# The sum of squares of the RMS norms: the eighth chunk joins GpSimd's additions, and TensorE sums over partitions once per token tile

**Trace summary.** The page is one execution under the profiler, slowest core; times in us unless marked ns, Lnnn a source line. Parts: engine busy times, 40 slices in busy tenths (PEclk is TensorE's granted clock), DMA queues, the critical chain, the costliest instruction groups (busy, mean ns, idle before and its releaser), DMA issues.

```text
span 3489.7 us, 47817 instructions; the slowest of 8 cores (3484.0 to 3489.7 us)
## 1 busy us (share of the span) xinstructions
PE 3258.0 (93%) x17256; PEld 1590.7 (46%) x17584; DVE 1411.1 (40%) x1851; ACT 1238.1 (35%) x1831; POOL 704.9 (20%) x815
## 2 busy tenths in 40 slices
PE   5999799999999989999989987999999998999998
PEld 2555234444455544444445542444445554444443
DVE  4544231111667772111364433311127777611116
ACT  4466431001566641100226655110026665311013
POOL 1100210000355560000230011100013556300003
PEclk9999999999999999999999999999999999999999
DMA  5111122121112123222101020321211122221212
GB/s 128 21 22 29 29 43 37 31 48 34 19 31 41 30 37 61 35 38 43 28 12 29 11 49 1 55 41 32 43 31 25 31 38 43 48 37 34 46 25 97
DMA packets 41860, 131.98 MB, mean 38 GB/s; under 512 B 4400, under 2 KB 4528, under 8 KB 41616
## 3 DMA queue, kind: packets, MB, share of 16 engines
q0 software_dynamic: 32688, 111.46, 18.7%
q1 hardware_dynamic: 8944, 17.44, 1.6%
HBM read 231.74 MB, written 8.59 MB: 69 GB/s over the span
## 4 chain that ended last, share of the span: by engine, by line
PE 83%; DVE 6%; issue 5%; ACT 4%; DMA 1%; POOL 0%; ACTq 0%; DVEq 0%; SPq 0%; POOLq 0%
PE ps L492 32%; PE ps L436 11%; PE ps L511 11%; PE ps L627 7%; PE ps L529 5%; PE ps L582 3%; PE ps L600 3%; PE ps L551 3%; PE ps L473 2%; PE ps L563 2%; DVE U L995 1%; DVE xT_sb L864 1%; PE ps L622 1%; ACT U L763 1%; DVE U L1055 1%
## 5 line engine op out<-in xcount | busy, mean ns | idle before, releaser
L492 PE MATMUL ps<-hT_sb,ring 128*128 128x512 bf16 x5142 | 1128.5, 379 | 12.2 <-ACT U L737 6.7
L492 PEld LDWEIGHTS ps<-hT_sb,ring 128*128 128x128 bf16 x5248 | 512.6, 98 | 627.4 <-issue 8.5
L737 ACT ACTIVATE U<-ps 128x2048 bf16<-128x2048 f32 x88 | 165.2, 1877 | 1371.2 <-PE ps L492 1347.3
L881 DVE TENSOR_TENSOR U<-U,ps 128x2048 bf16<-128x2048 bf16 x84 | 192.2, 2288 | 949.9 <-PE ps L492 899.6
L436 PE MATMUL ps<-U 128*128 128x512 bf16 x1752 | 412.4, 385 | 5.3 <-DVE U L970 3.4
L763 ACT ACTIVATE U<-ps 128x512 bf16<-128x512 f32 (+3 forms) x640 | 320.8, 531 | 194.4 <-PE ps L585 120.8
L511 PE MATMUL ps<-U,ring 128*128 128x512 bf16 x1756 | 385.6, 380 | 1.9
L627 PE MATMUL ps<-hT_sb,ring 128*128 128x512 bf16 x1488 | 362.7, 388 | 9.4 <-issue 4.5
L718 ACT ACTIVATE U<-xT_sb 128x512 f32<-128x512 f32 (+1 forms) x288 | 178.4, 628 | 369.1 <-DVE xT_sb L864 350.8
L1185 POOL TENSOR_TENSOR U<-U 128x512 f32<-128x512 f32 x160 | 203.6, 1273 | 378.3 <-ACT U L718 376.9
L600 PE MATMUL ps<-U 128*128 128x512 bf16 (+3 forms) x610 | 215.4, 353 | 63.8 <-ACT U L763 63.0
(11 more groups left out here) (126 smaller groups left out, 2979.8 us busy)
## 6 DMA issues: line engine op xcount, KB each, us to landing
ring<-ffn_in POOLq DMA_DIRECT2D x88, 512.0 KB, 5.8
ring<-ffn_out POOLq DMA_DIRECT2D x16, 896.0 KB, 7.5
xT_sb<-xT SPq DMA_DIRECT2D x8, 1024.0 KB, 18.9
U<-ffn_out POOLq DMA_DIRECT2D x16, 512.0 KB, 10.8
ring<-c_v POOLq DMA_DIRECT2D x16, 512.0 KB, 5.2
yT<-xT_sb SPq DMA_DIRECT2D x16, 512.0 KB, 3.4
ring<-ab_att POOLq DMA_DIRECT2D x8, 768.0 KB, 8.0
ring<-ab_cx POOLq DMA_DIRECT2D x8, 512.0 KB, 6.2
```

The source lines that it names most:

```text
L492: mm = nc.tensor.matmul(ps[:, 4 * up + t, :], lhsT=w[:, kc, c0:c0 + 128], rhs=hT[:, kc, t * 512:(t + 1) * 512], start=(kc == 0), stop=(kc ...
```

**Old kernel.**

| what | value |
|---|---|
| measured time, median of 3 runs | 3491.28 us |
| the profiled execution, span of its slowest core | 3489.7 us |
| TensorE (PE) busy in it | 3258.0 us, 93% |
| VectorE (DVE) busy | 1411.1 us, 40% |
| ScalarE (ACT) busy | 1238.1 us, 35% |
| GpSimd (POOL) busy | 704.9 us, 20% |
| GpSimd's additions of squares (L1185) | 160 of 1270 ns, and 32 that write `total`, 1270 ns |
| ones matmuls on `total` (L391) | 32, 380 ns each |
| chain that ended last, share of PE | 83% |

**Reference program.**

```python
def rms_norm(x, g):
    xf = x.astype(jnp.float32)
    y = xf * lax.rsqrt(jnp.mean(xf * xf, axis=-1, keepdims=True) + EPS)
    return (y * g.astype(jnp.float32)).astype(x.dtype)
...
    for layer in range(DEPTH):                      # DEPTH = 4
        h = rms_norm(x, norm_mix[layer])
        j = layer // 2
        if layer % 2 == 0:
            mix = fox_conv_layer(h, ab_w_in[j], fox_f_bias[j], conv_w[j], ab_w_out[j])
        else:
            mix = hgrn2_layer(h, c_w_in[j], lb[j], c_head_norm[j], c_w_out[j])
        x = x + mix.astype(x.dtype)
        h = rms_norm(x, norm_ffn[layer])
        x = x + swiglu(h, ffn_w_in[layer], ffn_w_out[layer]).astype(x.dtype)
    return rms_norm(x, final_norm)
```

**Patch.** GpSimd adds the square of chunk 7 as well: seven additions per tile, of which the seventh writes `total`, and the square of chunk 7 is now in float32, in the buffer that the odd chunks share. TensorE has one ones matmul per tile for norms 1 to 8. The waits follow: the matmul waits for the seventh addition, the square of chunk 0 of the next tile for the seventh instead of the sixth, and the square of chunk 1 no longer waits for the matmul. Norm 0 is not touched.

```diff
@@ sq_buf
             if n == 0:
                 return abuf(NORM_UNIT[n] * 4096 + ((t * 8 + c) % 4) * 1024, 1024)
-            if c == 7:
-                return abuf(NORM_UNIT[n] * 4096 + 4096, 1024)
             return abuf(NORM_UNIT[n] * 4096 + (0 if c == 0 else 2048 + 2048 * (c % 2)), 2048, F32)
@@ TensorE.ss
                 if n and c < 7:
                     return
                 if n:
-                    self.wait_ge(sum_done, (n, t, 6))
-                    nc.tensor.matmul(ps[:, b, :], lhsT=onesb, rhs=total[:, :], start=True, stop=False)
+                    self.wait_ge(sum_done, (n, t, 7))
+                    nc.tensor.matmul(ps[:, b, :], lhsT=onesb, rhs=total[:, :], start=True, stop=True
+                                     ).then_inc(ss_done.sem, ss_done.one((n, t, c)))
+                    return
                 self.wait_ge(sq_done, (n, t, c))
                 nc.tensor.matmul(ps[:, b, :], lhsT=onesb, rhs=sq_buf(n, t, c), start=(c == 0), stop=(c == NKC - 1)
                                  ).then_inc(ss_done.sem, ss_done.one((n, t, c)))
@@ ScalarE.square
                 elif n and c == 0 and t:
-                    self.wait_ge(sum_done, (n, t - 1, 6))
-                elif n and c == 1 and t:
-                    self.wait_ge(ss_done, (n, t - 1, 7))
+                    self.wait_ge(sum_done, (n, t - 1, 7))
                 elif n and c >= 3:
                     self.wait_ge(sum_done, (n, t, c - 2))
@@ Pool.aug_ones
                     self.wait_ge(res_done, (k, 3, 7))
-                    self.wait_ge(sum_done, (k, 3, 6))
+                    self.wait_ge(sum_done, (k, 3, 7))
@@ Pool.add
-                if n == 0 or c in (0, 7):
+                if n == 0 or c == 0:
                     return
                 self.wait_ge(sq_done, (n, t, c))
...
-                if c == 6 and t:
+                if c == 7 and t:
                     self.wait_ge(ss_done, (n, t - 1, 7))
-                nc.gpsimd.tensor_tensor(out=total[:, :] if c == 6 else acc, in0=acc, in1=sq_buf(n, t, c), op=ALU.add
+                nc.gpsimd.tensor_tensor(out=total[:, :] if c == 7 else acc, in0=acc, in1=sq_buf(n, t, c), op=ALU.add
                                         ).then_inc(sum_done.sem, sum_done.one((n, t, c)))
```

**Estimate beforehand.** TensorE was taken to bound the kernel where the change acts. Inside stages 1.2, fox -0.8, boundaries 7.0 and the end 1.4 summed to +8.8 us; with part perhaps made up later, 3499.3 us was predicted, range 3494.5 to 3503.0.

**After the run.** The edit cost 0.55% of the run time.

The kernel became slower: ratio 1.0055 (95% interval 1.0039 to 1.0070), 3508.95, 3510.66 and 3511.43 us against 3490.04 to 3491.97 us before. The profiled execution spans 3510.4 us (before: 3489.7). The number behind the sign is the standard error over dies.

What follows compares the result with a forecast made beforehand.

Steps and rivals of the forecast that it cites:

- Fewer matmuls: Between neighbouring tiles' sums on TensorE: 32 ones matmuls of 0.216 us taken away, winning at most 6.9 us.
- Inside a stage: Six stages: second tile's sum makes TensorE stand 0.86 us, net plus 0.64; first and third win 0.22; about +1.2 us.
- The boundaries: Five boundaries, one group of cover: TensorE stands 1.6 us, net 1.4, together 7.0 us; kernel's end adds about 1.4.
- Into hgrn: At boundaries into hgrn, two groups of matmuls cover the later sum: cost about zero.
- The long stretches: Two fox (attention) stages, with slack between attention steps, give back about 0.8 us; first tiles win 0.22 us each.
- The named way to the other side: Boundary stops only shorten TensorE's later waits; 32 matmuls won against the end's 1.4 us: about 3486 us; chance of faster 0.06.

**Why the prediction was wrong.**

The prediction had the direction and the place right and the size wrong: 3499.3 us (3494.5 to 3503.0) against a measured 3509 to 3511. The main cause of the slowdown is that TensorE stands at the stage boundaries. It runs its instructions in order, and the sum of the last token tile, which it needs before it can go on, has only one group of 8 matmuls of cover there; the seventh addition came to lie in front of that sum. With the change in the last tile of each stage only, the kernel was 13.6 us slower than before; with the change in the first three tiles only, 2.0 us; with all of it, 17.3 (mean spans of the cores).

Two terms failed. The stop at a boundary was sized too small, and a loss of granted clock had no term at all. The first alone would not have done it: with the measured boundary steps in place of the predicted ones the sum would be 2.8 us higher, about 3502 to 3503 us, at the upper end of the range. The times below are from one tile's sum to the next, medians over the cores of one profiled execution; they add up to 19.2 us.

- Fewer matmuls: 32 ones matmuls of 0.216 us less were put at no more than 6.9 us. That is right where there is no stop: most steps inside a stage went from 14.25 to 14.03 us.
- Inside a stage: a stop of 0.86 us in the second tile, where VectorE lags, and none in the first and the third, was foreseen. Measured were stops of 0.92 us in three ffn stages and 1.20 in one. In the two hgrn stages the second tile had no stop, though the prediction gave it one, and the first tile had one of 0.44 us. The twelve steps of this kind (second and third tiles of the ffn and hgrn stages) came to +2.3 us. The predicted 1.2 us hold the six first tiles as well; without these, at 0.22 us won each, they come to 2.5 us, so this size was met, with two errors that cancel.
- The boundaries, the mis-sized term: "TensorE, which has nothing else in order, stands 1.6 us, net 1.4", five times, and 1.4 us at the end, 8.4 us in all. The measured stop is 2.0 to 2.1 us at the five boundaries, and the six steps grew by 1.5 to 2.05 us each, 11.2 us. The addition was costed at its usual 1.27 us. At this place it runs beside VectorE's applies of the third tile, waits for one of them, and takes 1.81 us. With those applies held back until it was done, it took 1.26 us, the stop was 1.52 us (the 1.6 of the prediction), the six steps grew by 8.0 us, and the kernel was 4.9 us faster than the changed one.
- Into hgrn: "two groups cover it, about zero" held for the first of the two boundaries (-0.2 us) and not for the second (+1.5): there the addition took 2.71 us, being held up by two whole applies.
- The long stretches, the missing term: the attention stages were to give back 0.8 us, and the first tiles 0.2 us each, 2.1 us in all. The attention stages and the first parts of the hgrn and ffn stages took 4.8 us more in place of that. This is the largest part of the miss, about 7 of the 10.4 us between the predicted +8.8 and the measured +19.2. TensorE did not wait longer there (all its waits other than that for the additions came to 195 us in the mean core, 196 before); it ran more of the time at 1.2 GHz, which cost the mean core 5.7 us of full-speed time over the whole run. One source is shown: behind a stop of 2.06 us, 56 matmuls took 13.94 us on most cores in place of 12.25. With TensorE kept busy through the stops, the first parts of the ffn stages took 418.17 us on all cores in place of up to 419.86. What lowered the clock in the attention and hgrn stages stays open: there the kernels with and without these stops do not differ in an order that follows the stops.
- The named way to the other side (stops that only shorten later waits, 3486 us) did not occur: the 195 and 196 us of other waits say that none was shortened noticeably. TensorE is busy through most of a stage, so a stop of it is carried to the end.

The last stretch of the second attention stage shows what stays open. It is 35.6 us before on six cores and takes 37.0 us in the median core after the change, and 37.0 to 37.1 in the median core of all four experiments, whether or not the boundary stop is there. Two cores of the kernel before show 37.1 us too, with a granted clock of 0.91 in the second half of that stretch (a row gives the stretch, its length, the busy time of TensorE, its weight loads, VectorE, ScalarE and GpSimd with their counts, then the granted clock, the DMA share and GB/s):

```profile
2159.00:2177.00 18.00, 13.37 (x55) 4.94 (x55) 5.28 (x8) 9.52 (x19) 1.26 (x1) 0.91 0.00 1
```

and the changed kernel's core 1 shows the same at that place:

```profile
2171.00:2190.00 19.00, 14.16 (x58) 5.52 (x59) 5.18 (x8) 10.93 (x21) 3.47 (x3) 0.91 0.00 1
```

It is a fall of the clock that the variants of the order had on more cores than the kernel before, though not on all: with the change in the last tile only, two of six cores still took 35.6 us. Which wait of the attention triggers it was not tried.

The slowest core sets the time, and it grew by a little more (19 to 20 us) than the mean core (17.3): in the three executions it lies 3.2 to 6.4 us above the mean of the cores, before 3.6 to 6.4 us.

**What to carry to other kernels.**

Here a matmul saved was worth its 0.2 us only where TensorE would not have waited. Before moving the last link of a chain to a slower engine, find for each place where the chain is consumed how much work in TensorE's order covers it, and look first at the boundaries between stages, where the cover is least. Cost the moved operation by what runs beside it at that very place and not by its mean. If such a joining is wanted, keep the short form in the tile that has no cover: the change in the first three tiles only cost 2.0 us in place of 17.3. Even so it was no gain: the stops in the second tiles (3.3 us) used up what the matmuls saved in the other short steps and the last tiles (3.4 us).

**What the runs showed of the hardware.**

- GpSimd's addition and VectorE's `scalar_tensor_tensor`, both with two operands in SBUF, hold each other up. Apart they take 1.27 and 0.74 us. An apply that starts in the first 1.0 us of an addition ends 0.55 us after it (with the exception told below), so that most of them take about 1.16 us and the longest 1.8, and the addition is not lengthened by it. An addition that starts 0.04 us behind an apply takes 1.81 us and ends 1.1 us after it, while the apply keeps its 0.74 us. So one of the two waits and the other runs at full speed. Which one waits does not follow from the starts of the rows alone: the addition of 2.71 us started 0.26 us before the first of the two applies that it waited for (and 0.14 us after a MEMSET of VectorE). VectorE's residual addition, with one operand in PSUM, takes 0.67 to 0.69 us with or without GpSimd beside it. The Trainium skill, SBUF — State Buffer, section "Who interferes with whom", says that a VectorE instruction with two SBUF inputs contends with a GpSimd instruction that reads SBUF, and that the port pair they share is "an exclusive lock"; the trace agrees with that in the rows at 1.16, 1.75, 1.81 and 2.71 us.
- A stop of TensorE of 2.06 us was followed by a stretch at 1.2 GHz on some cores and not on others of the same execution, at a cost of 1.7 us, nearly that of the stop itself; filling the stop with matmuls whose result is thrown away took it away on all cores, and behind stops of 1.5 to 1.7 us, with VectorE's applies held back, none of six cores had it. The Trainium skill, TensorE: Matmul & The Clock Gate, section "Part 1: The HAM clock gate", says that "the default state is throttled, and activity releases the throttle"; the trace agrees with that as far as a stop brings the lower level and matmuls in its place keep the upper one.
